# The causal mask of the attention's diagonal tiles: a VectorE minimum on the probabilities instead of TensorE mask matmuls

### Which function is being tuned?

```python
s = jnp.einsum('bqhd,bkhd->bhqk', qi, k, preferred_element_type=jnp.float32) * scale
qpos = i * Q_BLOCK + jnp.arange(Q_BLOCK)
s = jnp.where(kpos[None, :] <= qpos[:, None], s, -jnp.inf)
p = jax.nn.softmax(s, axis=-1)
return jnp.einsum('bhqk,bkhd->bqhd', p.astype(v.dtype), v)
```

### Which lines change?

The mask matmuls and their tile go. A new step "mask" stands in the order behind S(u) for a diagonal unit u-1. In it VectorE waits for the exponential of the unit and takes the minimum of the two 128x128 diagonal squares of its PT buffer and a tile `keepb` that holds 3e38 where the key is allowed and 0 where it isn't; both squares are one instruction, through the strided view `PTd`. PV of a diagonal unit waits for that operation (semaphore `v_mask`) and no longer for the exponential itself. Waits for a free PT buffer stay as they were.

```diff
--- before.py
+++ after.py
@@ -170,6 +170,8 @@
                 fill, done, cost = [f for g in groups for f in group(g)], 0, 0.0
                 total = sum(weight(v) for v in range(u, u + UNITS))
             out.append(("S", u))
+        if 1 <= u < len(units) + 1 and units[u - 1][3] >= 2 * units[u - 1][1]:
+            out.append(("mask", u - 1))
         if u - 3 in ends:
             out.append(("rcp", ends.index(u - 3)))
         if 2 <= u < len(units) + 2:
@@ -273,7 +275,7 @@
     ident_b = A.tile(BF16, 128)
     ident_f = A.tile(F32, 128)
     ones_b = A.tile(BF16, 128)
-    maskb = A.tile(BF16, 128)
+    keepb = A.tile(BF16, 128)
     mask01 = A.tile(BF16, 128)
     eps_t = A.tile(F32, 1)
     half_t = A.tile(F32, 1)
@@ -306,6 +308,8 @@
     wga = at(o_Q + 8192, F32, 512)[96:128, :]
     V = [r3(at(o_V + 6144 * i, BF16, NT * 192), NT) for i in range(2)]
     PT = [r3(at(o_PT + 2048 * i, BF16, 1024), 2) for i in range(NPT)]
+
+    PTd = [{n0: r3(at(o_PT + 2048 * i + 2 * n0, BF16, 1280), 2)[:, :, 0:128] for n0 in (0, 256)} for i in range(NPT)]
     rc = [at(o_rc + 2048 * i, F32, 512) for i in range(2)]
     Kall = r3(at(o_K, BF16, 4 * S), 4)
     cqT = r3(at(o_cq, BF16, 3 * S), 3)
@@ -367,6 +371,12 @@
     def unit_n0(u):
         p, c, hh, k = UN[u]
         return 256 if k == 2 * c + 1 else 0
+
+    def on_diagonal(u):
+        p, c, hh, k = UN[u]
+        return k >= 2 * c
+
+    MASKS = [u for u in range(NU) if on_diagonal(u)]
 
     def block_of(u):
         p, c, hh, k = UN[u]
@@ -471,7 +481,7 @@
     d_q0 = [sem(f"d_q0_{c}") for c in range(NC4)]
     d_k1 = sem("d_k1")
     d_q = [None] + [sem(f"d_q{p}") for p in range(1, 4)]
-    p_pv, a_rln, a_rc = sem("p_pv"), sem("a_rln"), sem("a_rc")
+    p_pv, v_mask, a_rln, a_rc = sem("p_pv"), sem("v_mask"), sem("a_rln"), sem("a_rc")
     d_wga, d_gla = sem("d_wga"), sem("d_gla")
     a_gexp, a_gln, v_scan, a_dec, a_gB, a_gC = (
         sem("a_gexp"), sem("a_gln"), sem("v_scan"), sem("a_dec"), sem("a_gB"), sem("a_gC"))
@@ -806,15 +816,16 @@
                         e.wait_ge(d_k0[kt // 4], 32)
                     else:
                         e.wait_ge(d_k1, 32)
-                    mm = engine.matmul(bank(b + m)[:, n0:512], lhsT=Kall[0:96, i, kt * 128:(kt + 1) * 128], rhs=Qall[0:96, i, c * 512 + n0:(c + 1) * 512], start=True, stop=(j < 0))
-                    if j >= 0:
-                        mm = engine.matmul(bank(b + m)[:, n0:n0 + 128], lhsT=ident_b, rhs=maskb, start=False, stop=True)
+                    mm = engine.matmul(bank(b + m)[:, n0:512], lhsT=Kall[0:96, i, kt * 128:(kt + 1) * 128], rhs=Qall[0:96, i, c * 512 + n0:(c + 1) * 512], start=True, stop=True)
                 last_of(st, mm)
             elif st[0] == "PV":
                 u = st[1]
                 p, c, hh, k2 = UN[u]
                 n = block_of(u)
-                evacuated(("S", u))
+                if on_diagonal(u):
+                    e.wait_ge(v_mask, MASKS.index(u) + 1)
+                else:
+                    evacuated(("S", u))
                 e.wait_ge(g_vones, 1 if p % 2 == 0 else 2)
                 b = B.of["O", n][0]
                 if k2 == 0:
@@ -1012,6 +1023,7 @@
                 n0 = unit_n0(u)
                 b = filled(st)
                 if u >= NPT:
+
                     e.wait_ge(p_pv, u - NPT + 1)
                 elif u == 0:
 
@@ -1147,7 +1159,7 @@
         TS(out=ident_f, in0=iota_i, scalar1=0, scalar2=None, op0=ALU.is_equal).then_inc(v_const, 1)
         e.wait_ge(v_const, 1)
         CP(out=ident_b, in_=ident_f).then_inc(v_const, 1)
-        TS(out=maskb, in0=iota_i, scalar1=0, scalar2=-30000.0, op0=ALU.is_lt, op1=ALU.mult).then_inc(v_const, 1)
+        TS(out=keepb, in0=iota_i, scalar1=0, scalar2=3e38, op0=ALU.is_ge, op1=ALU.mult).then_inc(v_const, 1)
         TS(out=mask01, in0=iota_i, scalar1=0, scalar2=None, op0=ALU.is_ge).then_inc(v_const, 1)
 
 
@@ -1272,7 +1284,12 @@
                     piece_done(key)
 
         for st in ATTN:
-            if st[0] == "scale":
+            if st[0] == "mask":
+
+                u = st[1]
+                evacuated(("S", u))
+                TT(out=PTd[u % NPT][unit_n0(u)], in0=PTd[u % NPT][unit_n0(u)], in1=keepb.unsqueeze(1).to_broadcast([128, 2, 128]), op=ALU.min).then_inc(v_mask, 1)
+            elif st[0] == "scale":
                 n_o = st[1]
                 p, c, hh, k2 = UN[ENDS[n_o]]
                 vlo, slo = (0, 64) if hh == 0 else (64, 0)
```

### Where does the old version spend its time?

How to read it: one execution, slowest core, us unless ns; L and a number is a source line. 1 busy time by engine, 2 the same in 40 slices (tenths; PEclk the granted TensorE clock), 3 DMA queues, 4 the chain that set the end, 5 groups by cost and what they waited for, 6 DMA issues and landing times.

```text
span 788.0 us, 12472 instructions; the slowest of 8 cores (780.6 to 788.0 us)
## 1 busy us (share of the span) xinstructions
PE 725.7 (92%) x3888; PEld 353.4 (45%) x3888; DVE 400.6 (51%) x651; ACT 438.5 (56%) x788; POOL 81.6 (10%) x156
## 2 busy tenths in 40 slices
PE   1877879999999999999999999879999999999996
PEld 1533334544454444433336666434444444444442
DVE  5586666545345322266657888632222333333676
ACT  4567548888888788666667777422222111111544
POOL 3212010000000000000002333333000410000000
PEclk9989999999999999999999999989999999999998
DMA  8934517000000000410060000497020200000596
GB/s 194 229 92 115 87 20 127 1 15 1 1 15 1 1 1 1 84 25 1 1 107 2 2 2 2 89 236 131 0 54 1 54 0 1 1 1 1 192 311 246
DMA packets 12847, 48.10 MB, mean 61 GB/s; under 512 B 2528, under 2 KB 3040, under 8 KB 10736
## 3 DMA queue, kind: packets, MB, share of 16 engines
q0 software_dynamic: 3312, 19.47, 14.7%
q1 hardware_dynamic: 9472, 27.84, 11.5%
HBM read 56.80 MB, written 8.39 MB: 83 GB/s over the span
## 4 chain that ended last, share of the span: by engine, by line
PE 78%; DVE 6%; issue 6%; ACT 5%; DMA 3%; POOL 1%; SPq 1%; DVEq 0%; ACTq 0%; POOLq 0%
PE psum L926 14%; PE psum L855 8%; PE psum L921 7%; PE psum L839 7%; PE psum L809 6%; PE psum L936 6%; PE psum L827 6%; PE psum L748 6%; PE psum L915 4%; PE psum L711 3%; PE psum L846 2%; DMA arena<-x 2%; ACT arena L1020 1%; DVE arena L1236 1%; ACT arena L1035 1%
## 5 line engine op out<-in xcount | busy, mean ns | idle before, releaser
L1020 ACT ACTIVATE arena<-psum 128x1024 bf16<-128x1024 f32 (+1 forms) x160 | 145.5, 934 | 32.6 <-PE psum L809 17.1
L1110 ACT ACTIVATE arena<-psum 128x512 f32<-128x512 f32 x64 | 38.2, 597 | 162.4 <-PE psum L926 162.4
L926 PE MATMUL psum<-arena 128*128 128x512 bf16 x512 | 122.0, 381 | 0.0
L809 PE MATMUL psum<-arena 96*128 96x512 bf16 (+1 forms) x320 | 89.1, 347 | 5.0 <-ACT arena L1020 4.5
L855 PE MATMUL psum<-arena 128*128 128x512 bf16 x384 | 89.0, 379 | 1.3 <-ACT arena L1076 1.3
L827 PE MATMUL psum<-arena 128*128 128x512 bf16 (+1 forms) x320 | 84.7, 346 | 3.6 <-DVE arena L1281 3.3
L926 PEld LDWEIGHTS psum<-arena 128*128 128x128 bf16 x512 | 50.4, 98 | 61.5 <-issue 2.0
L748 PE MATMUL psum<-arena 128*128 128x512 bf16 x256 | 74.0, 378 | 0.4 <-DVE arena L1209 0.4
L921 PE MATMUL psum<-arena 128*128 128x512 bf16 x256 | 60.5, 379 | 0.0
L839 PE MATMUL psum<-arena 128*128 128x512 bf16 x256 | 58.2, 380 | 0.0
L1371 DVE SCALAR_TENSOR_TENSOR arena<-arena,psum 128x512 bf16<-128x512 f32 x32 | 22.0, 687 | 69.7 <-ACT arena L1110 69.7
(11 more groups left out here) (148 smaller groups left out, 1088.2 us busy)
## 6 DMA issues: line engine op xcount, KB each, us to landing
arena<-x SPq DMA_DIRECT2D x32, 512.0 KB, 5.9
arena<-w_blocks POOLq DMA_DIRECT2D x16, 1024.0 KB, 10.8
out<-arena SPq DMA_DIRECT2D x15, 512.0 KB, 3.9
arena<-w_cq POOLq DMA_DIRECT2D x3, 256.0 KB, 13.4
arena<-arena SPq DMA_DIRECT2D x12, 64.0 KB, 2.3
arena<-w_uq POOLq DMA_DIRECT2D x1, 576.0 KB, 10.6
arena<-g_in SPq DMA_DIRECT2D x1, 512.0 KB, 7.2
arena<-w_ckv POOLq DMA_DIRECT2D x1, 512.0 KB, 10.5
```

What stands on the lines that cost most here:

```text
L809: mm = engine.matmul(bank(b + m)[:, n0:512], lhsT=Kall[0:96, i, kt * 128:(kt + 1) * 128], rhs=Qall[0:96, i, c * 512 + n0:(c + 1) * 512], s ...
L926: mm = engine.matmul(bank(b), lhsT=wg[:, kc, cols], rhs=hT[:, kc, sl], start=(kc == 0), stop=(kc == 7))
L1020: engine.activation(out=PT[u % NPT][:, :, n0:512], in_=bank2(b)[:, :, n0:512], func=AF.Exp, scale=SCALE).then_inc(B.drained[b], 1)
L1110: engine.activation(out=yt[n % 2], in_=bank(b), func=AF.Tanh, scale=0.5).then_inc(B.drained[b], 1)
```

### What were the times without the change?

| | before |
|---|---|
| time, median of 3 runs | 790.96 us (787.63 to 790.98) |
| the profiled execution's own time | 789.55 us |
| span in the profile, slowest core | 788.0 us (cores 780.6 to 788.0) |
| granted TensorE clock, mean by core | 0.987 to 0.999 |
| PE busy | 725.7 us, 92% |
| ACT busy | 438.5 us, 56% |
| DVE busy | 400.6 us, 51% |

### What happened to the run time?

Run time went up by 0.77%.

The changed kernel took 795.18 us (median of 8 runs, 793.27 to 822.74) against 787.91 us before (median of 8 runs, 786.43 to 791.21): ratio 1.0077, 95% interval 1.0053 to 1.0101, slower by 0.8%.

The account below looks back on a forecast made before the run. The prediction took TensorE to set the pace of the attention stage: 7.7 us saved on mask matmuls less 1.2 us given back makes 6.5 us, so from 791.0 us it forecast 784.5 us, range 780 to 789 us.

Parts of the forecast that it names:

- 128 x 0.06 = 7.7 us off TensorE's own stream: Attention stage: removing 128 pipelined mask matmuls, counted 0.06 us each, saves TensorE 7.7 us, nearly all on the critical path.
- I give 1 to 1.5 us back for all this: Attention stage: late PVs, and evacuations and block scaling up to 0.4 us later, cost 1 to 1.5 us in all.
- looked at one unit: In the unit traced, PV began 1.3 us after its exponential ended, so a 0.42 us operation and a semaphore fit.
- strongest case for the other side: Minimums queue behind evacuations, or wait ahead of them, in most diagonal units: about 796 us; chance of slower 0.06.
- TensorE loses some 0.2 us in each of the 64: Size of the loss case in the diagonal units: 13 us lost against 7.7 gained.
- the granted clock as full: Attention stage, about 110 to 328 us: TensorE's granted clock was taken as full in the page's slices.
- 416 ns for each minimum: VectorE, attention stage: 64 added operations on 128x256 bf16, priced from the same shape, about 27 us on a half-idle engine.

Follow-up runs that it names:

- run 26: Not a follow-up run: the words count matmuls, 26 that TensorE ran in 4 us behind the thin stretch in the kernel before, against 8 after the change.

### Why was the prediction wrong?

The prediction was 784.5 us (780 to 789), 0.77 for faster. The kernel became slower, 795.18 us against 787.91.

**The main cause.** A PV matmul (TensorE's multiplication of the probabilities with V) of a diagonal unit (two tiles of 128 keys, of 160 units in the stage 64 on the diagonal) now waits for a minimum, and the minimum stands in VectorE's program order behind evacuations of projections. These take 0.69 us each, up to four in a row, and some can't start because they wait for TensorE's own earlier work, so that VectorE idles with the exponential ready. TensorE, which sets the pace, stands still meanwhile. Idle time in front of PV rose from 3.6 to 12.9 us, 8.4 of it ended by the minimum. Two runs show it. With the same 64 minimums at the same places, on scratch memory and with PV not waiting for them, the kernel took 787.13 us beside 789.64 for the kernel before (ratio 0.9963, where the change has 1.0077), and the attention stage 215 us in place of 224.2. With the minimums on the real data and PV waiting for them, but placed ahead of those evacuations, it took 789.74 beside 788.73 us (1.0013), and PV's wait for them fell from 8.4 to 0.2 us.

**The saving was over-sized.** The step "128 x 0.06 = 7.7 us off TensorE's own stream, nearly all of it on the path that sets the end". The 0.06 us holds: without any mask the gain is 0.12 us for the two mask matmuls of a unit where TensorE sets the pace. But the stage got only 5.3 us shorter, 217.6 to 212.3. In the kernel before, ScalarE had waited in front of 24 exponentials for a mask matmul and of 35 for scores, out of 160; most of the rest follow other ScalarE work back to back, and behind them the time saved on TensorE turns into waiting.

**The cost was under-sized, and this is the step that failed.** It read "I give 1 to 1.5 us back for all this". Worked out from the stages: 217.6 - 5.3 = 212.3 us, and the changed kernel took 224.2, so 11.9 us came back. Of these, 2.5 go with a fall of TensorE's clock (below): without a mask, but with such a fall of 6.8 us, the stage took 214.8 us, and the other 9.4 us are the cost beside it. The prediction looked at one unit, where the exponential was over 1.3 us before its PV. That was typical of the kernel before: the median of the 64 diagonal units was 1.4 us, and only one had less than the 0.54 us that the step takes where nothing stands in its way (0.10 us from the exponential to the minimum, 0.29 for it, 0.15 from there to PV). What a trace of the old kernel doesn't show directly is when the minimum's turn comes in VectorE's order. In 34 of the 64 units it began over 0.3 us behind its exponential's end, by up to 4.5 us (mean of all 64: 0.65). The text had this mechanism as its strongest case for the other side, minimums queued behind evacuations, and its sum, 13 us lost and 796 us (from 791.0, where the runs of the result have 787.91), came near to what was measured; it was given too little weight. Its form "TensorE loses some 0.2 us in each of the 64" was off. The attention goes four times through 40 units, two heads at a time; against the kernel without a mask, on a core with the same fall of the clock, the change costs 3.0, 2.8 and 2.7 us in the three passes that carry projections of later heads, 0.1 us in the last one, which has none, and 0.9 us behind the last scores. In that last pass it was 1.3 us faster than the kernel before, as was forecast of the whole.

**The clock had a part.** The prediction took the granted clock as full, from the one core of the page. At the start of the stage it fell from 2.4 to 1.2 GHz on five of the eight cores of the kernel before too, for 3.4 us on three and 6.8 us on two; what a fall costs is seen there: 217.6 us for the stage without, 219.1 with 3.4 us, 220.2 with 6.8. After the change it fell on all eight, for 6.8 or 10.2 us. The minimum of the second unit stands there behind six rope operations of 0.7 us and runs 3.6 us behind its exponential; in the 4 us behind a thin stretch (1.0 to 1.2 us busy of 4, in both kernels) TensorE ran 8 matmuls where it had run 26. That the waits for minimums bring the fall about isn't shown: with minimums that nobody waits for it fell on all eight cores as well, though on seven of them for 3.4 us only, and without any mask on five, as before. With the first four units masked by TensorE and all others by VectorE, the stage took 220.3 us on the three cores where the clock stayed up and 223.0 with a fall of 6.8 us, in place of 224.2. So 3.9 of the 11.9 us come with the first four units, about 1.2 by their waits and up to 2.7 by the clock, and the other 8 us come with the 60 later ones. The counts of falls are from one profiled execution each. The Trainium skill, page "TensorE: Matmul & The Clock Gate", section "What's actually happening", says that the throttled state is the default and that activity releases it. The rows agree in that the falls here stand behind a thin stretch, but three cores of the kernel before had the same stretch and no fall.

**VectorE's own time was next to no cost.** The prediction counted 416 ns for each minimum, from the row of a multiplication of the same shape, 27 us in all; it measured 288 ns, 18.0 us in all. With the minimums cut to 8 of 128 columns, but still waited for, the kernel took 793.93 us (ratio 1.0047), and the stage 222.6 in place of 224.2 us: their length is worth 1.6 us.

### What carries over to other kernels?

A short operation on an engine that is half idle isn't free when the pacing engine waits for it: what counts is when its turn comes in that engine's program order, so look at everything that stands ahead of it, above all at work that waits for the pacing engine itself. Slack from the producer's end to the consumer's start says only that the step would fit if its engine were free at once; take both over all units and at the ends of stages, not from one unit in mid-stream, and place such a step right behind its producer in the order and ahead of evacuations that can wait. Here that brought the kernel back to the time of before (ratio 1.0013) and not below it. What is removed from the pacing engine counts only where it does set the pace; here 5.3 of 7.7 us.

### What was not expected of the hardware?

- The row that priced the minimum hid a different kind of operand. Both are 128x256 bf16 from bf16 in the trace, but the old one multiplies with a float32 tensor (`dec`), one element of which is repeated along the innermost dimension, while the minimum's `keepb` is bf16 and only whole rows of it are repeated. It took 416 ns against 288. Which of the two differences does it no run here separates. The Trainium skill, page "VectorE: DVE Perf Modes", section "What auto-detection actually checks", says that the mode of two elements per cycle needs every tensor to be 16-bit, with a step of one; the old operand fails in both. The Trainium skill, same page, section "The TRN2 errata", gives (N+151)/0.96 ns for a float32 tensor_tensor; with half of N = 256 that makes an estimate of 291 ns, and with all of it 424 ns: 288 and 416 are within 2% of them.
- The metric of eight cores hides gains in one stage. In the merge stage, around 525 us, some cores lose 5 to 7 us (from the end of the attention to the end of the program 459 to 460.5 in place of 453.5 us), in every kernel: two of eight cores in the profile before, one after, four with the first units masked by TensorE and four without a mask. The slowest core is one of them in all seven profiles. So a stage that was 5.3 us shorter gave only 2.6 us (0.33% of 789.64) in the metric, while the mean over all cores and runs fell from 783.5 to 779.7 us.
- What these cores lose there isn't clock in the first place. Cores 1 and 0 of the kernel before:

```profile
525.95 4.28 DVE L1313 TENSOR_TENSOR arena<-arena 128x512 bf16<-128x512 bf16 x1 [1.30 <-ACT arena L1081]
526.21 5.46 POOL L657 TENSOR_SCALAR arena<-arena 128x2048 bf16<-128x2048 bf16 x1
530.38 1.01 PE L915 MATMUL psum<-arena 128*128 128x512 bf16 x2 [5.28 <-DVE arena L1313]
```

```profile
526.96 0.43 DVE L1313 TENSOR_TENSOR arena<-arena 128x512 bf16<-128x512 bf16 x1 [1.30 <-ACT arena L1081]
527.53 1.02 PE L915 MATMUL psum<-arena 128*128 128x512 bf16 x4 [1.42 <-DVE arena L1313]
```

  The same VectorE multiplication took 4.28 us on the first and 0.43 on the second, and TensorE, which waits for it, stood still for 5.28 us in place of 1.42. This stands in all 16 cores of the seven profiles that lose the time, and in none of the other 40; the clock fell during it or just behind, for 3.4 or 6.8 us, and the matmuls at the lower level add more. In all 16 a GpSimd scaling of weights (5.46 us) started 0.26 us behind that VectorE operation; its weights were there by then, where on core 0 it waited for them until 530.36. On seven other cores it started at the same distance and VectorE still took 0.43 us, and on the remaining 33 it started at another moment. That the two operations collide is likely, but not shown: no run moved the GpSimd operation, and why it would happen on 16 of 23 cores stays open.
- A fall of the clock cost the attention stage less than its length suggests: at half speed for 6.8 us TensorE could lose 3.4 us; the stage before was 2.6 us longer with it.
